# Who rounds the weights of twelve slabs a layer: ScalarE instead of GpSimd

**Profile.** How to read it: one execution, slowest core, us unless ns; L and a number is a source line. 1 busy time by engine, 2 the same in 40 slices (tenths; PEclk the granted TensorE clock), 3 DMA queues, 4 the chain that set the end, 5 groups by cost and what they waited for, 6 DMA issues and landing times.

```text
span 1862.3 us, 34643 instructions
## 1 busy us (share of the span) xinstructions
PE 1826.5 (98%) x12743; PEld 1646.0 (88%) x12743; DVE 1142.1 (61%) x1665; ACT 548.0 (29%) x1598; POOL 1380.0 (74%) x2432
## 2 busy tenths in 40 slices
PE   7999999999999999999999999999999999999999
PEld 7999888898999999999999998887767777888787
DVE  6998887877654333333368989888885543333233
ACT  4135565535212210101011156664360122010100
POOL 3776454656999898989898664436579999898985
PEclk9999999999999999999999999999999999999999
DMA  4221021112322222222232221111123222222222
GB/s 177 90 91 58 35 69 46 46 69 72 136 91 91 90 91 90 91 91 106 103 125 91 91 69 46 69 46 48 67 93 137 98 98 96 91 90 90 90 105 76
DMA packets 25404, 160.64 MB, mean 86 GB/s; under 512 B 3008, under 2 KB 3392, under 8 KB 7504
## 3 DMA queue, kind: packets, MB, share of 16 engines
q1 hardware_dynamic: 21744, 147.01, 22.4%
q10 hardware_dynamic: 3552, 12.15, 1.7%
HBM read 154.85 MB, written 4.29 MB: 85 GB/s over the span
## 4 chain that ended last, share of the span: by engine, by line
PE 83%; POOL 10%; issue 3%; DVE 2%; ACT 1%; DMA 0%; SPq 0%; POOLq 0%; DVEq 0%; ACTq 0%
PE psum L616 60%; PE psum L681 15%; POOL w_lo L510 7%; PE psum L711 2%; PE psum L743 2%; POOL w_hi L508 2%; PE psum L731 1%; POOL w_lo L517 1%; ACT e L931 1%; PE psum L719 1%; DVE mx L1202 1%; PE psum L788 1%; PE psum L760 1%; DMA identb<-identb 0%; ACT e L926 0%
## 5 line engine op out<-in xcount | busy, mean ns | idle before, releaser
L616 PE MATMUL psum<-u,w_hi 128*128 128x264 f32 (+1 forms) x4480 | 911.0, 315 | 20.4 <-DMA identb<-identb 12.2
L510 POOL TENSOR_TENSOR w_lo<-w_raw,w_hi 128x128 fp32r<-128x128 f32 x1760 | 902.2, 549 | 9.2
L616 PEld LDWEIGHTS psum<-u,w_hi 128*128 128x128 f32 x4480 | 675.6, 189 | 79.2 <-issue 22.8
L616 PE MATMUL psum<-u,w_lo 128*128 128x264 f32 (+1 forms) x2240 | 564.6, 312 | 0.0
L616 PEld LDWEIGHTS psum<-u,w_lo 128*128 128x128 f32 x2240 | 367.8, 189 | 25.1
L681 PE MATMUL psum<-w_hi,u 128*128 128x256 f32 (+1 forms) x1856 | 338.4, 284 | 2.6 <-ACT v_sb L891 1.5
L463 DVE SCALAR_TENSOR_TENSOR psum<-xg,pvec,psum 128x512 f32<-128x512 f32 x440 | 300.9, 751 | 4.4 <-DVE xg L1338 2.2
L681 PEld LDWEIGHTS psum<-w_hi,u 128*128 128x128 f32 (+1 forms) x1856 | 265.5, 173 | 11.7 <-issue 3.1
L681 PE MATMUL psum<-w_lo,u 128*128 128x256 f32 (+1 forms) x928 | 260.1, 280 | 0.0
L517 POOL TENSOR_TENSOR w_lo<-w_raw,w_hi 128x128 fp32r<-128x128 f32 x384 | 183.4, 518 | 75.2 <-ACT w_hi L913 34.3
L508 POOL TENSOR_SCALAR w_hi<-w_raw 128x2048 fp32r<-128x2048 f32 x110 | 212.3, 1930 | 0.0
(11 more groups left out here) (183 smaller groups left out, 1903.1 us busy)
## 6 DMA issues: line engine op xcount, KB each, us to landing
w_raw<-w_slabs SPq DMA_DIRECT2D x136, 1024.0 KB, 4.8
h<-x_t SPq DMA_DIRECT2D x4, 528.0 KB, 7.5
h<-x_t ACTq DMA_DIRECT2D x1, 2112.0 KB, 11.2
h_spill<-h ACTq DMA_DIRECT2D x8, 264.0 KB, 2.2
h<-h_spill ACTq DMA_DIRECT2D x1, 2112.0 KB, 10.1
out<-h SPq DMA_DIRECT2D x8, 256.0 KB, 2.0
r_b<-r_rows ACTq DMA_DIRECT2D x1, 1584.0 KB, 7.0
r_b<-r_rows ACTq DMA_DIRECT2D x1, 1536.0 KB, 7.4
```

Source lines behind the costliest of these rows:

```text
L510: last = nc.gpsimd.tensor_tensor(w_lo[:, b, c:c + P], w_raw[:, b, c:c + P], w_hi[:, b, c:c + P], ALU.subtract)
L616: last = nc.tensor.matmul(psum[:, 2 * slot + j, 0:n], w[:, b, cut], src[:, part, kc, at0:at0 + n], start=(kc == 0 and m == 0), stop=(kc == ...
```

**Old kernel.**

| what | value |
|---|---|
| time, median of 3 runs | 1861.83 us (1861.59 to 1864.11) |
| span of the profiled execution | 1862.3 us |
| TensorE matmul busy | 1826.5 us (98%) |
| GpSimd busy | 1380.0 us (74%) |
| VectorE busy | 1142.1 us (61%) |
| ScalarE busy | 548.0 us (29%) |
| GpSimd rounding of a slab, x110 | 1930 ns each, 212.3 us |
| GpSimd subtraction of one of 16 cuts of a slab, x1760 | 549 ns each, 902.2 us |
| share of the chain that ended last | PE 83%, GpSimd 10%, waits for nothing shown 3% |

**Reference program.**

```python
for l in range(DEPTH):                       # 2 layers
    u = rms_norm(h, norm_mix[l])
    proj = u @ w_in[l]                       # 1024 x 7168
    glu_in, q, k, v, gates = jnp.split(proj, SPLITS, axis=-1)
    a = glu_in + b_glu[l]
    a = a[..., :C_CONV] * jax.nn.sigmoid(a[..., C_CONV:])
    a = causal_depthwise_conv(a, conv_w[l], conv_b[l])        # 31 taps
    a = jax.nn.silu(layer_norm(a, conv_ln_g[l], conv_ln_b[l]))
    y_conv = a @ w_pw[l] + b_pw[l]
    # q, k: RMS norm per head, rotary positions; 8 heads of differential attention
    o = diff_attention(q, k, v, lam)
    o = rms_norm(o, subln[l], SUBLN_EPS) * (1.0 - lam_init)
    g_conv, g_attn = jnp.split(gates, 2, axis=-1)
    merged = jax.nn.sigmoid(g_conv) * y_conv + jax.nn.sigmoid(g_attn) * y_attn
    h = h + merged @ w_o[l]
    u = rms_norm(h, norm_mlp[l])
    h = h + jnp.square(jax.nn.relu(u @ w_up[l])) @ w_down[l]   # 1024 -> 4096 -> 1024
```

**Patch.** For slabs from the seventh gate slab to the second slab of the feed-forward network, twelve a layer, ScalarE writes `w_hi` and GpSimd only `w_lo`. ScalarE waits for the slab two before to be used up, and for the raw slab. Its roundings are put between its other work: two among the SiLUs of the convolution branch and the gates, one after every second tile of PW and of O. The ScalarE loop over the PW tiles, which was a hardware loop, is unrolled.

```diff
 SLABS = S_MLP + N_MLP
+S_HIGH = S_GATE + 6
+N_HIGH = N_QKV + S_MLP + 2 - S_HIGH
...
-                    split_low(s % 2, s // 2, layer * N_QKV + s - 1 - s0)
+                    split_low(s % 2, s // 2, layer * N_HIGH + s - 1 - s0)
...
                 for _ in taps:
                     pass
-                done = (s0 + N_QKV + 2) // 2
+                splits((s0 + N_QKV + 2) // 2, (layer * SLABS + S_HIGH) // 2)
+                for m, s in enumerate(range(layer * SLABS + S_HIGH, layer * SLABS + S_MLP + 2)):
+                    split_low(s % 2, s // 2, layer * N_HIGH + N_QKV + m + 1)
+                done = (layer * SLABS + S_MLP + 2) // 2
             splits(done, LAYERS * SLABS // 2)
...
             def w_high_part(layer, s):
 
                 b = s % 2
+                if s >= layer * SLABS + S_HIGH:
+                    act.wait_ge(w_used, s - 1)
                 act.wait_ge(w_landed[b], 16 * (s // 2) + 16)
                 nc.scalar.copy(w_hi[:, b, :], w_raw[:, b, :]).then_inc(w_high, 1)
...
                 row_evict(layer)
+                s0 = layer * SLABS
+                w_high_part(layer, s0 + S_HIGH)
                 gate_sigmoid(EARLY_GATES, EARLY_GATES + 2)
                 for i in range(NT):
...
                     if i == 1:
                         rows_spread(layer)
+                    if i == 3:
+                        w_high_part(layer, s0 + S_HIGH + 1)
+                w_high_part(layer, s0 + S_PW)
                 gate_sigmoid(EARLY_GATES + 2, 2 * NT)
+                w_high_part(layer, s0 + S_PW + 1)
...
-                with act.Fori(0, NT // 2) as i:
-                    for j in range(2):
-                        act.wait_ge(m_in, i * 2 + (layer * NT + j + 1))
-                        nc.scalar.copy(u[:, 0, ds(i * 2 + j, 1), lo:lo + n].rearrange("p o n -> p (o n)"), m_tmp[:, j, lo:lo + n]).then_inc(m_hi, 1)
+                for i in range(NT):
+                    act.wait_ge(m_in, layer * NT + i + 1)
+                    nc.scalar.copy(u[:, 0, i, lo:lo + n], m_tmp[:, i % 2, lo:lo + n]).then_inc(m_hi, 1)
+                    if i % 2:
+                        w_high_part(layer, s0 + S_PW + 2 + i // 2)
 
                 k0 = (layer * 2 + 1) * NT
                 for i in range(NT):
                     act.wait_ge(a_free[i % 2], a_read(layer, A_O, i // 2))
                     norm_tile(i, k0 + i, i % 2, layer, V_NMLP, u2)
+                    if i % 2:
+                        w_high_part(layer, s0 + S_O + 2 + i // 2)
```

**After the run.** Change in run time: +0.3%.

| | before | after |
|---|---|---|
| time, median of 6 runs each | 1863.51 us (1861.59 to 1864.44) | 1869.22 us (1866.89 to 1870.84) |
| span of the profiled execution | 1862.3 us | 1866.5 us |
| GpSimd busy | 1380.0 us | 1296.8 us |
| ScalarE busy | 548.0 us | 591.0 us |
| VectorE busy | 1142.1 us | 1104.3 us |

The ratio of the times is 1.003, with a 95% interval of 1.0021 to 1.004: 5.7 us slower, 3.9 to 7.5 by the interval. GpSimd's busy time fell by 83 us and VectorE's by 38 us, and the kernel got slower.

What follows compares the result with a forecast made beforehand. TensorE, busy 98% of the span, was taken to bound the kernel. 13 us of new waits less about 7 of old ones made it 6 us slower: 1867 us, range 1859 to 1874.

Steps and rivals of the forecast that it cites:

- The rounding is late by program order, so the kernel gets slower: PW and O slabs: ScalarE must first finish the second tile's merge or norm; low part after about 13.2 us, TensorE's slab 11.74.
- The wait comes at every second slab: Eight slabs behind projection and output tiles: a late slab gives the next its time back; four waits, 5 to 6 us, first layer.
- The subtraction takes 8.5 to 9.4 us: GpSimd's step after 1.93 us of rounding in those slabs, within 12.8 to 13.7 us from a tile's sums to the low part.
- 13 us of new waits less about 7 of old ones: TensorE over both layers: new waits of 5 to 6 and 7 to 8 us, less old ones; 6 us slower.
- At the gates the new order is near the old one: Gate slabs: ScalarE's rounding order stays near the old one; no term of its own in the sum.
- The waits of 9.1 us are all that the change can win: Whole run: TensorE stands still for GpSimd's low part only 9.1 us, the most to win, only partly in the slabs concerned.
- With no rounding on GpSimd, VectorE's adds run at their shortest and the old waits go (the way to 1855 us): Strongest opposite case: adds and subtractions at their shortest, low part in time, most old waits gone; 1855 us; faster given 0.13.

**Why the prediction was right, with terms that were too large.**

The main cause: ScalarE does the rounding in 1.9 us, as GpSimd did, but in its program the rounding stands behind the merge cast or the norm of the second tile of the slab two before, whose buffer it fills. So it starts 2.1 us after that buffer is free instead of 0.1, and the low part comes 11.7 to 12.2 us after that moment, where TensorE needs 11.7 us for the slab between in the first layer and 11.2 in the second. Eight slabs a layer are rounded that way, from the third of PW to the second of the feed-forward network. With the rounding moved ahead of the cast and the norm, and all else left, they took 182.8 us over both layers against 190.7 in the changed kernel and 186.8 before, and the kernel took 1859.59 us instead of 1869.22. TensorE was then busy without a gap there (182.0 of 182.0 us). So 4.0 us of the 5.7 by which the change slowed the kernel arise there.

- **The rounding is late by program order, so the kernel gets slower:** right. Predicted 1867 us, measured 1869.22, a ratio of 1.003 (1.0021 to 1.004).
- **The wait comes at every second slab:** right in the first layer. With only those eight slabs rounded by ScalarE, TensorE waited at 510, 535, 559 and 583 us, once in two slabs. In the second layer of the changed kernel a short wait ahead of them spread them out: some of the eight slabs in a row wait, for less each.
- **The subtraction takes 8.5 to 9.4 us:** too much. It took 8.1 us behind three tiles of PW and 7.7 behind those of O. Started later, it probably meets less of VectorE's work: with the rounding moved ahead it started 2.2 us earlier after the tile and took 8.8 us again. One of its 16 cuts takes 0.46 us at the median and 0.93 at most; by this estimate a slab of 9.43 us before holds about four long ones, (9.43 - 16 x 0.46) / 0.47, and one of 8.12 us about two. This term was mis-sized: with it the waits were forecast at 1.5 to 2 us each, while in the first layer they lengthened TensorE's tile step by 1.06 to 1.10 us in PW and about 0.6 in O.
- **13 us of new waits less about 7 of old ones:** both too large. Against the kernel that rounds first, in which nothing waits in the eight slabs, the changed kernel loses 8.0 us there and the kernel before 4.0. The difference is 4.0 us, not 6. The 7 us do not fit the forecast's own next step either: of the 9.1 us of waits listed before, 6.5 stood at the gates and the first two PW slabs, where little was to change, and only 2.5 in the eight slabs. That two terms too large by 5 and by 3 us left nearly the right difference was luck.
- **At the gates the new order is near the old one:** right, with no loss seen in time. With ScalarE rounding only the last two gate slabs and the first two of PW, the kernel took 0.9997 of the time before (0.9988 to 1.0006). But where three waits of 1.4, 1.8 and 0.8 us stood in the second layer, the changed kernel has one of 2.9 and two of 0.4, and in its profiled execution the granted clock behind the long one was 0.57 for 4 us. Such a fall costs 1.7 us, as much as all that the gates lost in that execution (1.6 us), and no term of the sum had it. That the total came out well is partly luck for this reason too.
- **The waits of 9.1 us are all that the change can win:** too narrow a reading. With the rounding first, the eight slabs won 4.0 us, where the waits listed before in them were 2.5 us. A listed wait costs about a quarter of a microsecond more than its idle time: one of 0.81 us lengthened the tile step from 5.84 to 6.90 us, one of 0.23 us before the change to 6.30.
- **With no rounding on GpSimd, VectorE's adds run at their shortest and the old waits go (the way to 1855 us):** the first is true, and not enough. VectorE's merge add fell from a median of 1365 ns to 708, and the kernel got slower all the same. The Trainium skill's page SBUF — State Buffer, section on SBUF's two separate sides, says that a VectorE instruction with two inputs from SBUF and a GpSimd instruction that reads SBUF take a shared pair of ports in turn, and that the later one stands still until the other's instruction is over. The trace agrees in the main: in the kernel before, an add begun at 500.92 beside GpSimd's rounding (500.24 to 502.16) lasted 1.79 us and ended 0.55 us after it; beside ScalarE's rounding (501.18 to 503.09, in the kernel that rounds first) one begun at 502.07 lasted 0.71 us.

Open: whether a low clock at the gates is commoner with the change. It fell in the second layer behind the long wait in all three profiles with the new order at the gates (the changed kernel, the one that rounds first, and the one with only four slabs a layer moved), but also once with the old order there. In the first layer it fell in two of these three behind like waits. The mean granted clock of whole executions leans that way without deciding it: it was 1.0 in none of 18 executions of the changed kernel and the one that rounds first, in 4 of 12 with only the four slabs moved, and in 12 of 26 of the kernel before.

**What to carry to other kernels.**

Work moved to an engine with more free time starts where that engine's program lets it, not when its inputs are there. Before such a move, take from the trace the moment at which the old engine began, and the instructions that the new one must end first; with two buffers and a slab time of 11.7 us, 2 us of delay are enough. Put the moved work ahead of what waits for another engine: the same instructions then gained 0.15% where behind it they lost 0.3%.

**What was not expected of the hardware.**

A wait of TensorE can be followed by a further loss, through the clock. Behind waits of 1.86 to 2.91 us at the gates the granted clock fell to half for some us: 0.57 over 4 us in the changed kernel, 1.7 us lost; once 0.59 over 8 us, 3.3 us lost. It is not certain to fall: behind a wait of 2.11 us in the first layer of the changed kernel it stayed at 1.00, and behind one of 2.12 us at the same place, with the rounding first, it was 0.73 over the 5 us from 475 to 480. Nor does it take so long a wait: in the profile of the kernel before it was 0.79 from 222 to 230 us, and the longest listed wait there was 0.73 us.

The times of one kernel spread along with this: executions of the kernel before with a mean granted clock of 1.0 took 1860.9 to 1862.5 us, those with 0.999 1862.8 to 1864.5, those with 0.998 1863.5 to 1867.1.
